# Decoder layer on eight cores: index products and attention logits paired on row halves of TensorE, four index banks, value remainders on GpSimd alone, another order of weight loads

## The edit

- The queries are laid out so that even index pairs lie on partitions 0 to 63 and odd ones on 64 to 127, and likewise the attention pairs, which now follow the index pairs. The index keys are copied to the upper half too (`ik_up`, by VectorE), and the attention keys to the lower half (ScalarE). Two products then stand one behind the other on different row halves of TensorE, each with a PSUM bank of its own.
- The four index products have four banks; VectorE takes the first straight from PSUM with the relu in its own instruction.
- The final sum of the index score and its scaling stand ahead of the masking of the keys; three sums of the modulation (`ada_sum` 17 to 19) move behind the index adds, two of them behind the gate rows.
- All `wv_lo` are made on GpSimd, in another order with the key convolutions; ScalarE makes the first value halves later.
- The first two loads of `wout` are issued behind `wqo` 3 to 5 and `wv` 2, the third behind `wv` 3, and the last behind the loads of the modulation blocks. The expert keys come in one load instead of two.

```diff
@@ -153,6 +153,7 @@
     v_aug = at("v_aug", [P, NT, M_HEADS, M_DH + 1], A4 + 14336)
+    ik_up = at("ik_up", [P, T], A4 + 14336)
     zq = at("zq", [P, M_HEADS, WIN], A4 + 22592)
@@ -257,7 +258,7 @@
     mv_bank = [bank[2], bank[3], bank[4], bank[6]]
-    idx_bank, logit_bank = bank[0:2], bank[0:2]
+    idx_bank, logit_bank = [bank[7], bank[1], bank[6], bank[0]], bank[0:2]
     mq_bank, mo_bank = bank[7], bank[5]
@@ -404,22 +405,22 @@
             ada_load(11)
+            wqo_load(3)
+            wqo_load(4)
+            wv_load(2)
+            wqo_load(5)
             wout_load(0)
-            wqo_load(3)
-            wv_load(2)
             wout_load(1)
-            wqo_load(4)
-            wqo_load(5)
-            wout_load(2)
             wqo_load(6)
             wv_load(3)
+            wout_load(2)
             wqo_load(7)
-            wout_load(3)
             block_pair_load(0)
...
             block_load(LATE)
+            wout_load(3)
@@ -436,8 +437,7 @@
             block_pair_load(RAW)
-            for side in range(2):
-                sp.dma_start(keys[64 * side:64 * side + 64, :, :], keys_in[side]).then_inc(S("keys_in"), 16)
+            sp.dma_start(keys[:, :, :], keys_in).then_inc(S("keys_in"), 16)
             sp.wait_ge(S("ada_used"), ADA_G1 + 8)
@@ -478,9 +478,7 @@
             pool.sem_inc(S("consts"), 1)
-            own.do(pool.memset(v_aug[:, :, :, M_DH:], 1.0))
-            own.do(pool.memset(valid1[:, 0:1], 0.0))
-            pool.sem_inc(S("pool_filled"), 1)
+            pool.memset(valid1[:, 0:1], 0.0).then_inc(S("pool_filled"), 1)
@@ -511,17 +509,20 @@
-            pool.wait_ge(S("qa_ready"), 1)
+            pool.wait_ge(S("idx_added"), PAIRS)
             value_low(0)
+            pool.memset(v_aug[:, :, :, M_DH:], 1.0).then_inc(S("pool_filled"), 1)
             value_low(1)
-            pool.wait_ge(S("score_ready"), 1)
             value_low(2)
...
             value_low(4)
+            conv_keys(1)
             pool.wait_ge(S("rows_ready"), 1)
-            for c in range(1, M_HEADS):
+            for c in (2, 3):
+                value_low(3 + c)
                 conv_keys(c)
+            value_low(7)
             conv_queries()
@@ -609,9 +610,9 @@
                 act.wait_ge(S("idx_dot"), p + 1)
-                if p >= 2:
+                if p >= 3:
                     act.wait_ge(S("idx_added"), p - 1)
-                A(relu[:, p % 2, :], idx_bank[p % 2][:, :], ACT.Relu).then_inc(S("idx_relu"), 1)
+                A(relu[:, p % 2, :], idx_bank[p][:, :], ACT.Relu).then_inc(S("idx_relu"), 1)
@@ -628,30 +629,29 @@
+            def keys_out(c):
+                A(zk[:, c, :], k_bank[c][:, :], ACT.Identity, bias=cols[:, C_MK + c:C_MK + c + 1]).then_inc(S("zk_ready"), 1)
             act.wait_ge(S("qa_done"), 1)
             A(qa_tok[:, :], bank[0][:, :], ACT.Copy).then_inc(S("tok_out"), 1)
-            value_high(0)
             act.wait_ge(S("qa_done"), 2)
...
             A(zmisc[:, :], bank[6][:, :], ACT.Identity, bias=cols[:, C_MISC:C_MISC + 1]).then_inc(S("a_out"), 1)
-            def keys_out(c):
-                A(zk[:, c, :], k_bank[c][:, :], ACT.Identity, bias=cols[:, C_MK + c:C_MK + c + 1]).then_inc(S("zk_ready"), 1)
-            value_high(1)
             act.wait_ge(S("misc_tr"), 1)
             A(misc[:, :, :], bank[6][:, :].rearrange("p (j e) -> p j e", j=NT), ACT.Copy).then_inc(S("misc"), 1)
-            idx_relu(0)
-            idx_relu(1)
+            for p in range(1, PAIRS):
+                idx_relu(p)
             act.wait_ge(S("qa_done"), 4)
             keys_out(0)
-            idx_relu(2)
-            idx_relu(3)
+            value_high(0)
             act.wait_ge(S("a_done"), KB)
...
                 keys_out(c)
+            value_high(1)
             value_high(2)
+            A(ia[0:64, :], ia[64:128, :], ACT.Copy).then_inc(S("ak_low"), 1)
             act.wait_ge(S("idx_added"), PAIRS)
@@ -899,31 +899,42 @@
             ada_sum(16)
-            ada_sum(17)
+            dve.wait_ge(S("a_out"), 1)
+            V.tensor_copy(ik_up[64:128, :], ia[0:64, :]).then_inc(S("ik_up"), 1)
+            def queries_ready(kind):
+                heads = slice(4 * kind, 4 * kind + 4)
+                V.tensor_tensor(qa[:, heads, :], bank[0][:, kind * 256:(kind + 1) * 256].rearrange("p (h t) -> p h t", h=4),
+                                cols[:, C_QA + 4 * kind:C_QA + 4 * kind + 4].unsqueeze(2).broadcast_to([P, 4, OWN]), ALU.add
+                                ).then_inc(S("qa_ready"), 1)
             dve.wait_ge(S("tok_tr"), 1)
-            V.tensor_tensor(qa[:, :, :], bank[0][:, :].rearrange("p (h t) -> p h t", h=A_HEADS),
-                            cols[:, C_QA:C_QA + A_HEADS].unsqueeze(2).broadcast_to([P, A_HEADS, OWN]), ALU.add
-                            ).then_inc(S("qa_ready"), 1)
+            queries_ready(0)
+            queries_ready(1)
...
                 own.did(V.tensor_copy(idx_w[half * OWN:(half + 1) * OWN, :], w))
-            ada_sum(18)
             own.settle()
             for p in range(PAIRS):
-                dve.wait_ge(S("idx_relu"), p + 1)
                 w = idx_w[:, p:p + 1]
                 if p == 0:
-                    ins = V.tensor_scalar(score[:, :], relu[:, 0, :], w, None, ALU.mult)
+                    dve.wait_ge(S("idx_dot"), 1)
+                    ins = V.tensor_scalar(score[:, :], idx_bank[0][:, :], 0.0, w, ALU.max, ALU.mult)
                 else:
+                    dve.wait_ge(S("idx_relu"), p)
                     dve.wait_ge(S("idx_added"), p)
...
                 ins.then_inc(S("idx_added"), 1)
-                if p == 1:
-                    ada_sum(19)
+            ada_sum(17)
+            dve.wait_ge(S("idx_sum"), 1)
+            own.do(V.scalar_tensor_tensor(out=score[:, :], in0=bank[0][:, :], scalar=IDX_SCALE, in1=causal[:, :],
+                                          op0=ALU.mult, op1=ALU.add))
+            dve.sem_inc(S("score_ready"), 1)
             dve.wait_ge(S("zk_ready"), M_HEADS)
@@ -931,10 +942,6 @@
             dve.sem_inc(S("zk_masked"), 1)
-            dve.wait_ge(S("idx_sum"), 1)
-            own.do(V.scalar_tensor_tensor(out=score[:, :], in0=bank[0][:, :], scalar=IDX_SCALE, in1=causal[:, :],
-                                          op0=ALU.mult, op1=ALU.add))
-            dve.sem_inc(S("score_ready"), 1)
@@ -946,13 +953,6 @@
                     dve.sem_clear(rnd)
-            def value_low(kb):
-                dve.wait_ge(S("wv_high"), kb + 1)
-                dve.wait_ge(S("wv_low"), kb)
-                V.tensor_tensor(wv_lo[:, kb % WV_SLOTS, :], wv_raw[:, kb % WV_RAW, :],
-                                wv_hi[:, kb % WV_SLOTS, :].bitcast(fp32), ALU.subtract).then_inc(S("wv_low"), 1)
@@ -968,10 +968,9 @@
             dve.sem_inc(S("rows_ready"), 1)
-            value_low(5)
+            ada_sum(18)
             best_keys(1)
-            value_low(6)
-            value_low(7)
+            ada_sum(19)
             dve.wait_ge(S("qo_done"), KB)
@@ -1287,10 +1286,10 @@
-                if p >= 2:
-                    pe.wait_ge(S("idx_relu"), p - 1)
-                mm(idx_bank[p % 2][:, :], qa[0:64, 2 * p:2 * p + 2, :].rearrange("p h t -> p (h t)"), ia[0:64, :],
-                   start=True, stop=True).then_inc(S("idx_dot"), 1)
+                half = slice(p % 2 * 64, p % 2 * 64 + 64)
+                heads = p // 2 * 2
+                mm(idx_bank[p][:, :], qa[half, heads:heads + 2, :].rearrange("p h t -> p (h t)"),
+                   (ik_up if p % 2 else ia)[half, :], start=True, stop=True).then_inc(S("idx_dot"), 1)
@@ -1343,31 +1342,33 @@
             ins.then_inc(S("misc_tr"), 1)
-            last_tile(k_bank[1], MK + P)
             pe.wait_ge(S("qa_ready"), 1)
+            pe.wait_ge(S("ik_up"), 1)
             index_product(0)
             index_product(1)
-            last_tile(k_bank[2], MK + 2 * P)
+            last_tile(k_bank[1], MK + P)
+            pe.wait_ge(S("misc"), 1)
+            pe.wait_ge(S("qa_ready"), 2)
             index_product(2)
             index_product(3)
+            last_tile(k_bank[2], MK + 2 * P)
             last_tile(k_bank[3], MK + 3 * P, "a_done")
+            pe.wait_ge(S("idx_added"), 1)
             own_queries(0)
...
             own_gates(0)
-            own_queries(1)
             pe.wait_ge(S("idx_added"), PAIRS)
             mm(bank[0][:, :], half_sum[:, :], score[:, :], start=True, stop=True).then_inc(S("idx_sum"), 1)
+            own_queries(1)
             own_gates(1)
...
-            pe.wait_ge(S("misc"), 1)
             pe.wait_ge(S("zk_ready"), M_HEADS)
...
                 pe.wait_ge(S("rows_ready"), 1)
-                pe.wait_ge(S("idx_relu"), PAIRS)
                 for j in range(NT):
@@ -1377,15 +1378,18 @@
-            def logits(p):
-                if p == 0:
+            def logits(first):
+                if first == 0:
+                    pe.wait_ge(S("ak_low"), 1)
                     pe.wait_ge(S("score_ready"), 1)
```

(21 more changed lines are left out.)

## The computation

```python
z = h @ w_in[l] + b_in[l]
mq, mk, mv, mo, mi, mf, aq, ak, av, iq, ik, iw = _split_cols(z)
...
# _dsa: 8 index heads and 8 attention heads of 64, one shared key each
rel = jax.nn.relu(jnp.einsum('bqhd,bsd->bqhs', qib, ki))
score = jnp.einsum('bqhs,bqh->bqs', rel, wib).astype(jnp.float32) * idx_scale
score = jnp.where(admissible[None], score, -jnp.inf)
_, idx = lax.top_k(score, n_sel)                 # n_sel = 128
...
s = jnp.einsum('bqhd,bqkd->bqhk', qb, kg).astype(jnp.float32) * att_scale
p = jax.nn.softmax(s, axis=-1).astype(vg.dtype)
return jnp.einsum('bqhk,bqkd->bqhd', p, vg)
...
# after the mixing: 8 heads choose 16 experts each, of 16384
x = x + g2[:, None] * _peer(h2, w_peer_q[l], peer_sub_keys[l], peer_u[l], peer_v[l])
```

## Where the time went without the edit

| | before |
|---|---|
| time, median of 3 | 378.82 us (378.39 to 380.38) |
| profiled execution, its time | 378.5 us |
| its span on the slowest core | 376.6 us (the eight cores 370.2 to 376.6) |
| TensorE matmul busy | 273.3 us, 73% |
| VectorE busy | 242.9 us, 64% |
| ScalarE busy | 147.5 us, 39% |
| GpSimd busy | 104.4 us, 28% |
| DMA | 117.53 MB, mean 312 GB/s |
| chain that ended last | DMA 49%, TensorE 30%, VectorE 9% |

### One profiled run, no edit

One profiled execution on the slowest core, in us unless ns is written; L12 is line 12 of the kernel. 1 busy time (PEld: TensorE's weight loads), 2 busy tenths in 40 slices (PEclk: granted clock), 3 DMA queues, 4 the chain that ended last, 5 costly groups with the idle time before them and its releaser, 6 DMA issues.

```text
span 376.6 us, 4402 instructions; the slowest of 8 cores (370.2 to 376.6 us)
## 1 busy us (share of the span) xinstructions
PE 273.3 (73%) x1468; PEld 167.0 (44%) x1468; DVE 242.9 (64%) x569; ACT 147.5 (39%) x372; POOL 104.4 (28%) x106
## 2 busy tenths in 40 slices
PE   5888699999999989953577666096663556666664
PEld 2654467576686666843544232062221322222222
DVE  2789596878999789780996345953439734333352
ACT  2633223699367532112464324242322532222223
POOL 2000000243593000163157444054321173240000
PEclk9999999999989999995879599789755585555556
DMA  7999999999999688999999999999999999999980
GB/s 192 346 340 322 337 316 302 332 330 332 336 339 327 225 265 254 312 329 318 338 326 332 332 333 338 326 334 318 335 333 335 322 336 326 334 335 335 332 296 32
DMA packets 18185, 117.53 MB, mean 312 GB/s; under 512 B 2162, under 2 KB 2162, under 8 KB 6258
## 3 DMA queue, kind: packets, MB, share of 16 engines
q0 software_dynamic: 9504, 67.11, 53.2%
q1 hardware_dynamic: 8514, 50.08, 41.0%
q10 hardware_dynamic: 146, 0.07, 0.1%
HBM read 117.00 MB, written 0.26 MB: 311 GB/s over the span
## 4 chain that ended last, share of the span: by engine, by line
DMA 49%; PE 30%; DVE 9%; issue 4%; POOL 3%; ACT 3%; SPq 1%; another core or an unknown queue 1%; POOLq 0%; DVEq 0%; ACTq 0%
DMA ring<-in_experts,expert 15%; DMA ring_more<-in_experts,expert 14%; DMA ring<-in_experts,half_row 8%; DMA ada_raw<-in_ada 5%; PE bank L1230 4%; PE bank L1232 4%; DMA wa_raw<-in_w_a 4%; PE bank L1231 4%; PE bank L1590 3%; DMA wqo_raw<-in_w_qo 3%; POOL ring L546 2%; PE bank L1428 2%; PE bank L1299 2%; PE bank L1387 1%; PE bank L1275 1%
## 5 line engine op out<-in xcount | busy, mean ns | idle before, releaser
L1590 PE MATMUL bank<-ring,diag 128*64 128x256 f32 x352 | 66.6, 523 | 44.9 <-ACT diag L795 42.2
L1199 DVE CUSTOM_DVE_ANT_0 dot_junk<-ring,h_tok 128x1024 f32<-128x1024 f32 x44 | 53.2, 1225 | 54.6 <-DMA ring<-in_experts,expert 52.0
L546 POOL DMA_INDIRECT ring<-in_experts,expert x42 | 50.7, 1206 | 96.7 <-PE bank L1590 52.4
L1590 PEld LDWEIGHTS bank<-ring,diag 128*64 128x64 f32 x352 | 34.2, 183 | 81.8 <-issue 79.3
L1590 PE MATMUL bank<-ring_more,diag 128*64 128x256 f32 x160 | 34.2, 557 | 27.8 <-ACT diag L795 27.8
L791 ACT ACTIVATE gelu<-dots 128x1 f32<-128x1 f32 x64 | 12.8, 200 | 93.1 <-DVE dots L1199 93.1
L1199 DVE CUSTOM_DVE_ANT_0 dot_junk<-ring_more,h_tok 128x1024 f32<-128x1024 f32 x20 | 24.3, 1224 | 27.0 <-DMA ring_more<-in_experts,expert 26.8
L1590 PEld LDWEIGHTS bank<-ring_more,diag 128*64 128x64 f32 x160 | 16.0, 191 | 46.2 <-issue 45.5
L546 POOL DMA_INDIRECT ring_more<-in_experts,expert x20 | 20.1, 1005 | 42.3 <-PE bank L1590 32.7
L511 POOL TENSOR_TENSOR wv_lo<-wv_raw,wv_hi 128x512 fp32r<-128x512 f32 x5 | 6.3, 1277 | 76.7 <-DVE qa L904 65.8
L795 ACT ACTIVATE diag<-half_sum,coef 128x64 f32<-128x64 f32 x64 | 22.2, 348 | 9.4 <-PE bank L1590 7.5
(11 more groups left out here) (292 smaller groups left out, 504.8 us busy)
## 6 DMA issues: line engine op xcount, KB each, us to landing
ada_raw<-in_ada SPq DMA_DIRECT2D x8, 1024.0 KB, 16.7
wa_raw<-in_w_a SPq DMA_DIRECT2D x8, 896.0 KB, 13.4
ada_early<-in_ada SPq DMA_DIRECT2D x6, 1024.0 KB, 18.0
wqo_raw<-in_w_qo SPq DMA_DIRECT2D x8, 512.0 KB, 11.8
wout<-in_wout SPq DMA_DIRECT2D x4, 1024.0 KB, 13.8
wq<-in_wq SPq DMA_DIRECT2D x4, 1024.0 KB, 10.0
wg<-in_g SPq DMA_DIRECT2D x4, 1024.0 KB
x<-in_x SPq DMA_DIRECT2D x4, 512.0 KB, 8.6
```

The source lines that it names most:

```text
L546: pool.indirect_dma_start(out=ring_slot(n), out_offset=None, in_=experts, in_offset=bass.IndirectOffsetOnAxis(ap=expert[:, pair, k:k + 1], ...
L1199: V.tensor_tensor_reduce(out=dot_junk[:, n % 2, :], in0=ring_slot(n)[:, 0:D], in1=h2_tok[:, :], scale=1.0, scalar=0.0, op0=ALU.mult, op1=A ...
L1590: ins = mm(y_bank[k][below(half), 0:D // 4], diag[:, n % 2, :], v[:, c], start=(n == 0), stop=(n == SLOTS - 1))
```

## Forecast, written ahead of the run

TensorE and VectorE were taken to bound the stage where the change acts; the smaller of 4.3 and 3.5 us passes on, DMA idle time covering it; 3.3 us off gives 375.5 us, 8 times in 10 between 372.5 and 380.

## Timing with the edit

Slower: a run takes 1.2% more time than it did.

| | before | after |
|---|---|---|
| time, median | 378.61 us (377.85 to 380.38, 4 runs) | 383.26 us (382.44 to 384.24, 4 runs) |
| ratio, 95% interval | | 1.0117 [1.0071, 1.0164] |
| span of the profiled execution, slowest core | 376.6 us | 379.9 us |

What follows compares the result with a forecast made beforehand.

Steps and rivals of the forecast that it cites:

- The index score comes some 2 us earlier by its shorter chain: VectorE, ahead of the selection: a shorter chain brings the index score some 2 us earlier, helping the first mask start earlier.
- The first mask starts 3.5 us earlier: VectorE, selection end: without value remainders (2.84 us), with two modulation sums instead and an earlier score, about 3.5 us earlier.
- TensorE saves 4.3 us ahead of the key products: TensorE: index part two times 0.95 us, first two logits 1.05, wqo pause 1.3; last two logits may add 1.05.
- The smaller of two savings passes on: End of the stage: the smaller of TensorE's 4.3 us and VectorE's 3.5 us passes to it.
- The DMA engines have idle time to give: Expert stage: DMA share 0.81 from 122 to 140 us leaves 3.4 us idle and some behind, just covering the gain.
- The strongest way to the other side: DMA queue dry some 3 us near 75 us, last wout holding wq and wide blocks: 381 us; slower by over 0.5%: 0.15.

## Looking back

### Why the prediction was wrong

The forecast was a gain of 3.3 us, from 378.82 to 375.5. The kernel is slower, by 1.2% (383.26 against 378.61 us). Distances below are from the first transpose of the queries on each core, as medians of the eight cores where nothing else is said; the clock "falls" where a stretch shows half clock.

**The main cause: TensorE's saved time became pauses, and its clock fell to half behind them.** Two products on different row halves do run at once: a pair of index products takes 1.06 us instead of 1.91. But the saved time ends in waits that others set. In the kernel before, TensorE still set the pace ahead of the key products (of the convolved queries with the keys of the mLSTM) on five of eight cores; in the changed kernel six of eight begin them 0.55 us behind the queries, which themselves come later. TensorE reaches its wait for the mLSTM heads 0.9 us earlier, measured from the heads, and stands there for 2.11 us instead of 1.20, on every core. Behind that wait the granted clock falls from 2.4 to 1.2 GHz for some 3 to 7 us on seven of eight cores, which never happened there in the profiled execution before; the products that follow lie on the path, so the first expert gather comes 25.9 or 27.5 us behind the heads instead of 24.3. Three cores fell between the first logits and the heads as well; one of them fell for 10 us in the key products and was the latest of all to reach the gather, 96.1 us behind its first query transpose against 90.6 for the latest before. With four useless matmuls in the two pauses, ahead of the key products and ahead of the heads' transposes, the changed kernel took 1.0053 of the time before instead of 1.0117: some 2.4 us of the 4.65 are the clock behind these two pauses. The kernel before, with two such matmuls at the same places, took 0.9999. What the filling leaves agrees with the direct part below: the mean distance to the first gather is 90.27 us in the one filled kernel and 88.32 in the other, 1.95 us apart, and 0.0053 of the time is 2.0 us. Behind the gathers, some 216 us of expert rows follow, whose pace hardly changes, and the time is that of the slowest core, so one fall on one core can be enough. The page "TensorE: Matmul & The Clock Gate" of the Trainium skill says, in "What's actually happening", that how busy TensorE has lately been sets which of the two clocks it gets; the traces agree in direction, with the two levels only (0.50 and 1.00 in stretches that lie inside one).

**The rest: the stage itself ends 1.5 us later instead of 3.5 earlier.** The prediction took the value remainders off VectorE (2.84 us ahead of the query bias) and asked what that frees. It did not ask what they cost on GpSimd, which makes the convolved queries that the key products wait for. These are ready at 50.62 us instead of 48.28. Nor did it count that GpSimd's work slows VectorE's beside it: four short maskings of the keys took 2.34 us instead of 0.48 next to the value remainders, and two row instructions 3.5 instead of 1.8 next to the convolutions. With the value work put back alone the scan was 1.21 us again, the heads came at 63.98 us, near the 63.89 of before, and the ratio was 1.0083 [1.0054, 1.0113] instead of 1.0117. Some 0.8 us stayed: the first mask came at 53.59 us, between the 52.80 of before and the 54.64 of the change, because the scaling of the score still stood ahead of the masking of the keys and a modulation sum of 1.22 us ahead of the scaling. The page "SBUF — State Buffer", section "SBUF: two separate sides", of the Trainium skill states that VectorE, where it reads two inputs from SBUF, and GpSimd lock a shared pair of ports for a whole instruction; the maskings and both row instructions do read two inputs, and the trace agrees, as the selection's maxima, with one input, took 0.69 us in both kernels, in the changed one also beside GpSimd's work. No run separates this slowing from the later queries.

Point by point:

- *The index score comes some 2 us earlier by its shorter chain.* Right in itself: 9.53 us instead of 12.16. Nothing was left of it one step on: the first maximum of the selection starts at 12.20 instead of 12.38, as the masking of the keys, which had filled a wait ahead of the scaling, now stands behind it, and is slow beside GpSimd. This is the step that the sum lacked first.
- *The first mask starts 3.5 us earlier, as VectorE is rid of the value remainders and the score comes sooner.* Failed, and wrong in sign: 54.64 us instead of 52.80. The selection began no earlier, VectorE's instructions beside GpSimd took longer, the query bias came at 42.19 instead of 40.90, and GpSimd's convolved queries 2.3 us later; 1.5 of these went when the value work was put back.
- *TensorE saves 4.3 us ahead of the key products: 3 by pairs, 1.3 of waiting for a block of query weights (wqo).* The size of a pair was right. The 1.3 us of waiting was not to be had: core 5 waits 1.84 us for these blocks instead of 1.28. The key products wait for GpSimd's queries; they begin 1.5 us later.
- *The smaller of two savings passes on.* The step that failed most: it treats saved TensorE time as worth nothing at worst. With value work and loads as before and the pairs left, the kernel took 1.0068 [1.0037, 1.0099] of the time before, some 2.5 us; by the trace about 0.8 of them are the later first maximum (13.15 us instead of 12.38), and all eight cores fell behind the wait for the heads. As the traces read, a saving ahead of a wait was a cost.
- *The DMA engines have idle time to give.* Not put to the test, as there was no gain to pass on. They used it: on the slowest core their share from 122 to 140 us was 1.00 instead of 0.81.
- *The strongest way to the other side was a DMA queue that runs dry near 75 us and later behind a held load, to 381 us.* From 70 to 80 us the share was 0.88 or more on every core, so that the queue lacked 1.2 us at most there. The second half came: 0.73 from 110 to 120 us on the slowest core. It cost nothing that shows: with the held loads let go the share is 1.00 there, and the ratio stays at 1.0127 [1.0109, 1.0145]. The direction of this rival was right and its mechanism wrong. The range, up to 380 us, excluded the result because neither the clock nor GpSimd had a place in it.

What each profiled execution shows, by core (distance from the first query transpose to the first gather, in us; half clock summed over those 88 us):

| kernel | mean distance | least | mean half clock | ratio |
|---|---|---|---|---|
| before | 88.55 | 87.47 | 0.9 | 1 |
| before, two pauses filled | 88.32 | 87.64 | 0.0 | 0.9999 |
| the change | 92.35 | 89.67 | 10.2 | 1.0117 |
| the change, two pauses filled | 90.27 | 89.75 | 4.7 | 1.0053 |
| the change, loads let go | 93.43 | 89.66 | 12.4 | 1.0127 |
| the change, logits one at a time | 92.61 | 89.78 | 9.4 | 1.0089 |
| the change, value work as before | 90.84 | 89.71 | 9.8 | 1.0083 |
| all pairs, value work and loads as before | 91.61 | 90.16 | 10.7 | 1.0068 |
| index pairs alone, the same | 90.04 | 88.27 | 3.8 | 1.0070 |
| index pairs alone, two pauses filled | 91.53 | 89.52 | 8.5 | 1.0056 |

A row is one execution of its kernel, and the falls vary; the ratio is of all executions that count. For the kernel with the logits one at a time and for the index pairs with two pauses filled it was the longest that counts (378.8 and 376.5 us against medians of 377.6 and 375.1), for the index pairs alone the shortest (375.2 against 376.2). The one core of the kernel with the loads let go that shows no half clock at all stands at 89.66, 2.2 us above the best of before: that is the direct part.

What stays open: why a core falls and its neighbour does not. Two cores with the same program and the same 1.15 us pause differed, and a core with pauses of 2.9, 1.3 and 2.1 us did not fall at all. The length of the wait for the heads does not settle it: behind 1.2 us the clock fell on none of eight cores before the change, on two of eight with the logits one at a time, and on five of eight with the index pairs alone. Nor does every fall need a pause: two cores of one kernel fell with none ahead, right behind 1.6 us of small matmuls on the gate rows. Shown is that the falls behind the two waits went away where the waits were filled: the one with the whole change, and the one with the index pairs alone. For the index pairs alone the share of the clock is read from traces, not shown: with two pauses filled that kernel fell at a third place, and no run has brought it back to the time before. Its three cores without half clock reach the gather at 88.3 us, 0.8 above the 87.5 of the three cores of before that also waited for the queries. These 0.8 us are the later first maximum. No run has put the maskings back ahead of the scaling, and none has the logits in pairs, the value work as before and the pauses filled.

### What to carry to other kernels

Work taken off TensorE is worth something only where TensorE ends the stage. Ahead of a wait that another engine sets it lengthens the pause, and the clock may fall behind it, for the products that do lie on the path; look at the granted clock of every core right behind each pause, before and after, and put a few matmuls into the pause as a test. Work moved to an engine that "has time" should be followed to what that engine produces next, and to what it slows beside it.

### What was not expected of the hardware

- Behind pauses of 0.8 to 2.1 us the half clock came, for 3 to 10 us. Behind 1.2 us at one and the same place it came on none of eight cores of the kernel before and on five of eight of the kernel with the index pairs.
- Useless matmuls in two pauses made the changed kernel 0.6% faster and the kernel before 0.0%.
- Two float32 products of 64 rows by 512 columns on the two row halves took 1.06 us together, 1.91 one behind the other.
- Four maskings of 128x28 elements took 0.48 us with GpSimd idle, and 1.56 to 2.35 beside its subtraction of 128x512.
